# Two experts' weights in one transfer, and a ring of eight buffers in place of nine

## The chip, the cores and the metric

The kernel runs on one NeuronCore of a Trainium2 chip. The metric is the device time of one execution in microseconds (us), the median of several runs. The profile is one execution, recorded by the hardware profiler.

## The reference, cut to what matters

Two transformer blocks run one after the other on 512 tokens of width 1024, in float32. The first ends in a mixture of experts; it is the part that the change touches:

```python
N_EXPERTS = 64; TOP_K = 2; D_EXPERT = 512; D_MODEL = 1024
...
gates = g_p * e_p / jnp.sum(e_p, axis=-1, keepdims=True)
expert = g_idx * EXPERTS_PER_GROUP + e_idx
...
def expert_block(args):
    xb, e = args
    hdn = jax.nn.silu(xb @ w_gate[e]) * (xb @ w_up[e])
    return hdn @ w_down[e]
...
out = jnp.zeros((n_tok + 1, D), f32).at[slot_tok].add(ys.astype(f32) * slot_gate[:, None])[:n_tok]
```

Each token goes to two of 64 experts. Every expert has three matrices (gate, up, down) of 1024 x 512 float32 values, 2 MB each, so all experts together are 192 matrices, about 403 MB, and each is read once.

## The kernel before, in words

The program is a row of stages, each a block in which the five engines run their own instruction streams and wait for each other's semaphores. In the order of time they are the first mixer (`first_mixer`), the routing (`route`), the experts (`experts`), the sum over a token's two experts (`combine`), and then the second block with its own mixer and its retrieval of single-neuron experts (`peer`), which takes more than half of the time.

`experts` takes the 64 experts in 32 pairs. An expert has 64 slots for tokens, and a pair fills the 128 columns of TensorE's output: half 0 is the first expert, half 1 the second. For each pair q TensorE does this (lines 1236 to 1245): `into` with the gate matrices, `into` with the up matrices, `turn_tokens` (the transposes of the next pair's tokens), `turn_hidden` (the transposes of the hidden values) and `down`. ScalarE takes the SiLU, VectorE multiplies and copies, and GpSimd (POOL) gathers the tokens of a pair by an indirect DMA and scatters its results to HBM (`expert_rows`).

The weights come through a ring of `MOE_RING` = 9 buffers of 2 MB (line 45). Matrix n of the order gate, gate, up, up, down, down, and then the next pair, goes to buffer n % 9. Eight buffers are one tensor (`ffn1w_w` in the profile); the ninth is `core.w.rows` (`sb_rows`), which earlier stages use for other things (lines 1411 and 1412). Each buffer has a semaphore `landed[n]`, which rises by 16 with each transfer.

Two places issue weights, both on SyncE's queue (SPq):

- in `route`, before the experts start (lines 860 to 867): the first eight matrices at once; then, for each of four groups of tokens, the wait for the scaled rows and their store to HBM (`token_rows`); then the wait for all four stores, and the ninth matrix, since its buffer held those rows;
- in `experts` (lines 1187 to 1189): for each further matrix the wait until the phase that read its buffer is over (`used[kind]`, raised once per pair by the last matmul of the gate, up or down phase), and its transfer.

On TensorE, `into` (line 1112) and `down` (line 1130) wait for the two buffers of their pair, one semaphore each, before the first matmul. With nine buffers a pair's two buffers are neighbours or lie at the two ends of the ring:

```python
def slots_of(q, kind):
    return [(6 * q + 2 * kind + half) % RING for half in range(2)]
```

Experts with more tokens than slots would be served by a loop after the 32 pairs (`spilled`), which reads buffers 0 to 5. With the given inputs it does not run.

Of the kernel before, what the change touches and what calls it, by code (L numbers as in the profile page):

```python
# [22 lines left out]
P = 128  # L23
D = 1024
KD = D // P
# [14 lines left out]
N_GROUPS, PER_GROUP, D_EXPERT = 8, 8, 512  # L40
# [1 line left out]
KE = D_EXPERT // P  # L42
SLOTS = 64
SPILL = (2 * SEQ - 1) // SLOTS
MOE_RING = 9
MOE_BLOCKS = N_EXPERTS + SPILL + 1
EMPTY = 4 * SEQ

# [4 lines left out]
RING = 10  # L53
# [745 lines left out]
def route(core, A, y, wr, landed, gathered, T_rows, gates, block_tok, spill):  # L799
# [6 lines left out]
    with core.stage("route") as st:  # L806
# [14 lines left out]
        slf, slots, su, sf = st.sb("slf", [P, W]), st.sb("slots", [P, W], U32), st.sb("su", [P, 2, W], U32), st.sb("sf", [P, 2, W])  # L821
# [25 lines left out]
        source = expert_rows_of(A)  # L847
# [4 lines left out]
        with nc.Block() as block:  # L852
            @block.sync
            def _(sp):
                for dst, src in ((router, "w_router"), (bias, "b_router"), (tri, "before"), (io, "iota128"), (tok, "places")):
                    sp.dma_start(dst[:], A[src]).then_inc(loaded, 16)
                for m in range(U, KD):
                    sp.wait_ge(w_used[m % U], turns + m // U)
                    sp.dma_start(w_tile[:, m % U], A["w_out"][m]).then_inc(w_ready[m % U], 16)
                for n in range(MOE_RING - 1):  # L860
                    sp.dma_start(wr[n], source[n % 6 // 2][2 * (n // 6) + n % 2]).then_inc(landed[n], 16)
                for i in range(NT):
                    sp.wait_ge(scaled, i + 1)
                    sp.dma_start(T_rows[i * P:(i + 1) * P], rows[:, i]).then_inc(saved, 16)
                sp.wait_ge(saved, 16 * NT)
                last = MOE_RING - 1
                sp.dma_start(wr[last], source[last % 6 // 2][2 * (last // 6) + last % 2]).then_inc(landed[last], 16)

            @block.tensor
            def _(pe):  # L870
# [202 lines left out]
def expert_rows_of(A):  # L1073

    return (A["w_gate"].rearrange("e p k f -> e p (k f)"), A["w_up"].rearrange("e p k f -> e p (k f)"),
            A["w_down"].rearrange("e p k f -> e p (k f)"))


def experts(core, A, wr, landed, gathered, work, T_rows, Y_rows, block_tok, spill):

    nc, ps, ident = core.nc, core.psum, core.ident
    F, RING, PAIRS = D_EXPERT, MOE_RING, N_EXPERTS // 2
    S2 = 2 * SLOTS
    GATE, UP, DOWN = 0, 1, 2
    gain = core.vec[:, VEC["ffn_dims"]]
    source = expert_rows_of(A)
    uses = PAIRS * 6
    with core.stage("moe") as st:
# [10 lines left out]
                                         "gpool", "gpe"))  # L1099

        def weights(slot, k, width, c0, n):
            return wr[slot][:, k * width + c0:k * width + c0 + n]

        def turn_tokens(pe, u, n, wait):
            pe.wait_ge(gathered[u], wait)
            pe.wait_ge(x_ready, n)
            pe.sem_inc(gate_pe, 1)
            for k in range(KD):
                last = nc.tensor.transpose(ps[:, k // 4, (k % 4) * S2:(k % 4 + 1) * S2], xg[:, u, k::KD], ident[:])
            last.then_inc(turned, 1)  # L1110

        def into(pe, kind, bank, u, slots, waits):
            for half in range(2):
                pe.wait_ge(landed[slots[half]], waits[half])
            for k in range(KD):
                for half in range(2):
                    r = slice(SLOTS * half, SLOTS * half + SLOTS)
                    last = nc.tensor.matmul(ps[r, bank], xT[:, u, k, r], weights(slots[half], k, F, 0, F),  # L1118
                                            start=k == 0, stop=k == KD - 1)
            last.then_inc(used[kind], 1)  # L1120
# [7 lines left out]
            last.then_inc(h_turned, 1)  # L1128

        def down(pe, n, slots, waits):  # L1130
            for half in range(2):
                pe.wait_ge(landed[slots[half]], waits[half])
            pe.wait_ge(h_ready, n + 1)
            pe.wait_ge(yo_ready, 2 * n)
            for b in range(2):
                for k in range(KE):
                    for half in range(2):
                        r = slice(SLOTS * half, SLOTS * half + SLOTS)
                        last = nc.tensor.matmul(ps[r, 6 + b], hT[:, k, r], weights(slots[half], k, D, b * 512, 512),  # L1139
                                                start=k == 0, stop=k == KE - 1)  # L1140
            last.then_inc(used[DOWN], 1)
# [28 lines left out]
        def slots_of(q, kind):  # L1170
            return [(6 * q + 2 * kind + half) % RING for half in range(2)]

        def waits_of(q, kind):
            return [16 * ((6 * q + 2 * kind + half) // RING + 1) for half in range(2)]
        SPILLS = (SPILL + 1) // 2
        EACH = uses // RING

        def spilled(engine, body):
            n_spill = engine.value_load(spill[0:1, SPILL + 1:SPILL + 2], min_val=0, max_val=SPILL + 1)
            with engine.Fori(0, SPILLS) as b:  # L1180
                with engine.If(n_spill > b * 2):
                    body(b)

        with nc.Block() as block:
            @block.sync
            def _(sp):
                for n in range(RING, uses):
                    sp.wait_ge(used[(n - RING) % 6 // 2], (n - RING) // 6 + 1)
                    sp.dma_start(wr[n % RING], source[n % 6 // 2][2 * (n // 6) + n % 2]).then_inc(landed[n % RING], 16)

                def body(b):
                    for half in range(2):
                        e = sp.value_load(spill[0:1, slice_of(b * 2 + half)], min_val=0, max_val=N_EXPERTS - 1)
                        for kind in range(3):
                            sp.wait_ge(used[kind], b + PAIRS)
                            sp.dma_start(wr[2 * kind + half], source[kind][e]).then_inc(landed[2 * kind + half], 16)
                spilled(sp, body)

            @block.gpsimd
# [34 lines left out]
            @block.tensor  # L1234
            def _(pe):
                turn_tokens(pe, 0, 0, 16)
                for q in range(PAIRS):
                    pe.wait_ge(x_ready, q + 1)
                    pe.wait_ge(hd_ready, q)
                    into(pe, GATE, 2, q % 2, slots_of(q, GATE), waits_of(q, GATE))  # L1240
                    into(pe, UP, 3, q % 2, slots_of(q, UP), waits_of(q, UP))
                    if q + 1 < PAIRS:
                        turn_tokens(pe, (q + 1) % 2, q + 1, 16 * ((q + 1) // 2 + 1))
                    turn_hidden(pe, q)
                    down(pe, q, slots_of(q, DOWN), waits_of(q, DOWN))

                def body(b):
                    waits = [(b + EACH + 1) * 16] * 2
                    turn_tokens(pe, 0, b + PAIRS, (b + PAIRS // 2 + 1) * 16)
                    pe.wait_ge(x_ready, b + PAIRS + 1)  # L1250
                    pe.wait_ge(hd_ready, b + PAIRS)
                    into(pe, GATE, 2, 0, (0, 1), waits)
                    into(pe, UP, 3, 0, (2, 3), waits)
                    turn_hidden(pe, b + PAIRS)
                    down(pe, b + PAIRS, (4, 5), waits)
                spilled(pe, body)
# [28 lines left out]
def slice_of(n):  # L1285
    return bass.ds(n, 1)
# [114 lines left out]
def first_block(core, A):  # L1401
    nc = core.nc
    T_rows = nc.dram_tensor("token_rows", (SEQ, D), F32, kind="Internal").ap()
    Y_rows = nc.dram_tensor("expert_rows", (2 * SEQ, D), F32, kind="Internal").ap()
    with core.stage("ffn1") as st:
        y = core.y
        gates = st.sb("gates", [P, 2, NT])
        block_tok, spill = st.sb("block_tok", [2 * SLOTS, MOE_BLOCKS // 2, 2], U32), st.sb("spill", [1, SPILL + 2], U32)
        first_mixer(core, A, y)
        with core.stage("ffn1w") as s2:  # L1410
            ring = s2.sb("w", [P, MOE_RING - 1, KD * D_EXPERT])
            wr = [ring[:, n] for n in range(MOE_RING - 1)] + [core.w.rows[:].rearrange("p k c -> p (k c)")]
            landed = [s2.sem(f"landed{n}") for n in range(MOE_RING)]
            gathered = [s2.sem(f"gathered{u}") for u in range(2)]
            route(core, A, y, wr, landed, gathered, T_rows, gates, block_tok, spill)
            experts(core, A, wr, landed, gathered, y, T_rows, Y_rows, block_tok, spill)
        combine(core, A, Y_rows, gates)
# [1101 lines left out]
```

## Time and profile before

| what | value |
|---|---|
| three runs | 3166.19, 3173.21, 3176.14 us; median 3173.21 us |
| the profiled execution | 3166.64 us |
| its span in the profile | 3164.8 us (1.84 us lie around it) |
| busy: TensorE matmul, weight load | 2715.8 us (86%), 1397.1 us (44%) |
| busy: VectorE, ScalarE, GpSimd | 1352.4 us (43%), 583.7 us (18%), 719.7 us (23%) |
| moved by DMA | 1043.30 MB, mean 330 GB/s |
| weights of the experts in use | first gate matmul at 369.74 us, last down phase from 1322.20 us |

The busy times are sums over the whole span, and the stages have different limits, so they say little about one stage. A share of DMA is the mean busy share of the core's 16 DMA engines: 1.00 means that all of them always had a packet. One transfer is spread over the 16 engines, and its semaphore has its full count when the last of them is through. The time "to landing" runs from the issue to that moment. In the timeline of a queue, several issues in a row are merged into one row, whose duration then holds the waits between them.

### The profile page before, as it was taken

The page shows a single profiled execution, that of the slowest core. Times are in us where ns is not written, and L with a number is a line of the kernel's source. Part 1 is how long each engine was busy: PE and PEld are TensorE (multiplying, and loading weights), DVE is VectorE, ACT ScalarE, POOL GpSimd, SP SyncE. Part 2 cuts the span into 40 slices and gives each one's busy share as a digit, 9 for nine tenths or more (in the row PEclk, how much of TensorE's full clock was granted, in tenths as well). Part 3 has the DMA queues.
Part 4 walks back from the last instruction along what each step waited for, and adds up shares of the span by engine and source line. Part 5 has one row for each costly group of instructions (what it writes and reads, how often), then busy time and mean ns, then how long its engine had stood idle before and what let it go on. Part 6 is the DMA issues. An engine that isn't in the chain of part 4 may idle for free. (4 is left out here: it accounts for less than half of the span.)

```text
span 3164.8 us, 27344 instructions
## 1 busy us (share of the span) xinstructions
PE 2715.8 (86%) x9860; PEld 1397.1 (44%) x9860; DVE 1352.4 (43%) x3244; ACT 583.7 (18%) x1349; POOL 719.7 (23%) x622
## 2 busy tenths in 40 slices
PE   8999697887878887669999899999788788788787
PEld 5755333333333333244558756665344344343332
DVE  2162300000000000055422566676777777777774
ACT  2132100000000000012101123222322322222222
POOL 0000010000000000001440144444344344444442
PEclk9899799999999899979999999999999899999889
DMA  4003699999999999531114599999999999999997
GB/s 145 27 20 121 262 425 426 427 426 426 427 426 420 421 417 419 232 129 41 61 47 161 201 426 426 426 425 414 418 424 427 407 423 426 427 426 417 416 422 328
DMA packets 137126, 1043.30 MB, mean 330 GB/s; under 512 B 21840, under 2 KB 22816, under 8 KB 46496
## 3 DMA queue, kind: packets, MB, share of 16 engines
q0 software_dynamic: 82944, 545.32, 41.3%
q1 hardware_dynamic: 54048, 496.24, 38.3%
q8 instruction: 79, 1.29, 0.2%
q14 instruction: 55, 0.45, 0.0%
HBM read 1045.67 MB, written 20.97 MB: 337 GB/s over the span
## 5 line engine op out<-in xcount | busy, mean ns | idle before, releaser
L2150 PE MATMUL psum<-peer_ring,peer_diag 128*128 128x512 f32 x2048 | 966.7, 626 | 174.0 <-ACT peer_diag L2204 173.6
L2019 POOL DMA_INDIRECT peer_ring<-in_peer_uv,peer_pick x512 | 574.3, 1122 | 932.6 <-PE psum L2150 738.1
L2310 DVE CUSTOM_DVE_ANT_0 peer_ring<-peer_ring,sb_rows 128x1024 f32<-128x1024 f32 x512 | 625.2, 1225 | 362.8 <-DMA peer_ring<-in_peer_uv,peer_pick 354.0
L2150 PEld LDWEIGHTS psum<-peer_ring,peer_diag 128*128 128x128 f32 x2048 | 400.7, 200 | 700.9 <-issue 444.1
L1118 PE MATMUL psum<-ffn1w_w,sb_y 128*64 128x512 f32 x1872 | 504.6, 649 | 96.1 <-DMA ffn1w_w<-in_w_up 51.9
L1163 DVE TENSOR_TENSOR sb_y<-psum,sb_y 128x512 f32<-128x512 f32 x32 | 22.1, 692 | 874.9 <-ACT sb_y L1146 874.9
L1118 PEld LDWEIGHTS psum<-ffn1w_w,sb_y 128*64 128x64 f32 x1872 | 174.6, 149 | 362.1 <-issue 360.4
L2204 ACT ACTIVATE peer_diag<-sb_ident,peer_mix 128x128 f32<-128x128 f32 x512 | 177.5, 394 | 667.2 <-DVE peer_mix L2320 661.2
L1139 PE MATMUL psum<-ffn1w_w,moe_hT 128*64 128x512 f32 x864 | 226.4, 594 | 35.7 <-DVE moe_hT L1168 35.7
L1513 PE MATMUL psum<-sb_y,sb_tiles 128*128 128x512 f32 (+1 forms) x640 | 227.7, 514 | 19.2 <-PEq L104 18.5
L1211 POOL DMA_INDIRECT expert_rows<-sb_tiles,ffn_block_tok x32 | 32.2, 1005 | 891.4 <-ACT sb_tiles L1152 891.4
L1513 PEld LDWEIGHTS psum<-sb_y,sb_tiles 128*128 128x128 f32 x640 | 121.6, 192 | 114.1 <-issue 105.6
L1139 PEld LDWEIGHTS psum<-ffn1w_w,moe_hT 128*64 128x64 f32 x864 | 79.2, 137 | 155.7 <-issue 155.7
L1146 ACT ACTIVATE sb_y<-psum 128x512 f32<-128x512 f32 x32 | 19.1, 597 | 594.4 <-PE psum L1118 594.4
L1118 PE MATMUL psum<-sb_rows,sb_y 128*64 128x512 f32 x176 | 88.1, 659 | 27.4 <-DMA ffn1w_w<-in_w_up 27.4
L2038 PE MATMUL psum<-sb_y,sb_tiles 128*128 128x256 f32 x480 | 108.2, 379 | 0.0
L2197 ACT ACTIVATE peer_acts<-peer_dots 128x2 f32<-128x2 f32 x256 | 52.1, 203 | 299.1 <-DVE peer_dots L2310 299.0
L2038 PEld LDWEIGHTS psum<-sb_y,sb_tiles 128*128 128x128 f32 x480 | 91.0, 190 | 22.9 <-issue 12.0
L324 PE MATMUL psum<-mix_xn,sb_tiles 128*128 128x264 f32 x384 | 91.0, 398 | 7.4 <-DVE mix_xn L674 4.4
L1152 ACT ACTIVATE sb_tiles<-psum 128x512 f32<-128x512 f32 x64 | 34.7, 595 | 314.6 <-PE psum L1139 314.6
L324 PEld LDWEIGHTS psum<-mix_xn,sb_tiles 128*128 128x128 f32 x384 | 74.4, 196 | 23.3 <-issue 9.9
L1748 POOL TENSOR_TENSOR mix_K<-mix_z,mix_F 128x2048 f32<-128x2048 f32 x6 | 35.6, 5926 | 190.0 <-DVEq L1825 125.0
(421 smaller groups left out, 2420.3 us busy)
## 6 DMA issues: line engine op xcount, KB each, us to landing
ffn1w_w<-in_w_gate SPq DMA_DIRECT2D x64, 2048.0 KB, 33.1
ffn1w_w<-in_w_down SPq DMA_DIRECT2D x54, 2048.0 KB, 35.7
ffn1w_w<-in_w_up SPq DMA_DIRECT2D x53, 2048.0 KB, 33.9
sb_rows<-in_w_up SPq DMA_DIRECT2D x11, 2048.0 KB, 36.5
sb_tiles<-in_w_in2b SPq DMA_DIRECT2D x44, 512.0 KB, 3.4
sb_rows<-in_w_down SPq DMA_DIRECT2D x10, 2048.0 KB, 32.2
sb_tiles<-in_w_query SPq DMA_DIRECT2D x30, 512.0 KB, 7.8
sb_tiles<-in_w_out SPq DMA_DIRECT2D x24, 512.0 KB, 3.4
```

What stands on the lines that cost most here:

```text
L324: last = nc.tensor.matmul(ps[:, bank(name) + half, 0:HALF], w_tile[:, n % U, k], xn[:, k, c], start=k == 0, stop=k == KD - 1)
L1118: last = nc.tensor.matmul(ps[r, bank], xT[:, u, k, r], weights(slots[half], k, F, 0, F), start=k == 0, stop=k == KD - 1)
L1139: last = nc.tensor.matmul(ps[r, 6 + b], hT[:, k, r], weights(slots[half], k, D, b * 512, 512), start=k == 0, stop=k == KE - 1)
L1152: act.activation(yo[:, u, b * 512:(b + 1) * 512], ps[:, 6 + b], ACT.Copy).then_inc(yo_ready, 1)
L1513: last = nc.tensor.matmul(ps[:, bank_of(n), 0:width], w_tile[:, n % U, c], xn[:, c, 0:width], start=c == 0, stop=c == KD - 1)
L1748: pool.tensor_tensor(K[:, n % 2], k, F[:, n % 2], ALU.mult).then_inc(kl, 1)
L2019: pool.indirect_dma_start(out=ring[:, slot], out_offset=None, in_=A["peer_uv"], in_offset=bass.IndirectOffsetOnAxis(ap=pick[:, i, j:j + 1] ...
L2038: last = nc.tensor.matmul(ps[:, 4, side * HT:(side + 1) * HT], core.w.tiles[:, u, k], hn[:, k, half * HT:(half + 1) * HT], start=k == 0, s ...
L2150: last = nc.tensor.matmul(ps[:, BANK[i] + c], diag[:, b % DIAGS, x], ring[:, slot, D + 512 * c:D + 512 * (c + 1)], start=False, stop=end, ...
L2197: act.activation(acts[:, b % DIAGS], dots[:, i, j:j + BATCH], ACT.Gelu).then_inc(gelued, 1)
L2204: act.activation(diag[:, b % DIAGS, x], ident[:], ACT.Copy, scale=mix[:, b % DIAGS, x:x + 1]).then_inc(diagonal, 1)
L2310: dve.tensor_tensor_reduce(ring[:, n % RING, 0:D], ring[:, n % RING, 0:D], hr[:, i], 1.0, 0.0, ALU.mult, ALU.add, dots[:, i, j + x:j + x + ...
```

## The change

A pair's two matrices of a kind now come in one transfer of 4 MB, from two neighbouring experts into two neighbouring buffers. The ring has eight buffers, all in one tensor; `core.w.rows` is no longer part of it. There are four semaphores, one for each pair of buffers. In `route` four such transfers are issued and no later one; in `experts` each wait on `used[kind]` is followed by one transfer instead of standing ahead of each of two. `into` and `down` wait for one semaphore. The loop for overfull experts has its waits adjusted.

```diff
-MOE_RING = 9
+MOE_RING = 8
...
-                for n in range(MOE_RING - 1):
-                    sp.dma_start(wr[n], source[n % 6 // 2][2 * (n // 6) + n % 2]).then_inc(landed[n], 16)
+                for n in range(0, MOE_RING, 2):
+                    e = 2 * (n // 6)
+                    sp.dma_start(wr[:, n:n + 2], source[n % 6 // 2][e:e + 2].rearrange("e p f -> p e f")).then_inc(landed[n // 2], 16)
                 for i in range(NT):
                     sp.wait_ge(scaled, i + 1)
                     sp.dma_start(T_rows[i * P:(i + 1) * P], rows[:, i]).then_inc(saved, 16)
                 sp.wait_ge(saved, 16 * NT)
-                last = MOE_RING - 1
-                sp.dma_start(wr[last], source[last % 6 // 2][2 * (last // 6) + last % 2]).then_inc(landed[last], 16)
...
         def into(pe, kind, bank, u, slots, waits):
-            for half in range(2):
-                pe.wait_ge(landed[slots[half]], waits[half])
+            pe.wait_ge(landed[slots[0] // 2], waits)
...
         def waits_of(q, kind):
-            return [16 * ((6 * q + 2 * kind + half) // RING + 1) for half in range(2)]
+            return 16 * ((6 * q + 2 * kind) // RING + 1)
...
-                for n in range(RING, uses):
+                for n in range(RING, uses, 2):
+                    e = 2 * (n // 6)
                     sp.wait_ge(used[(n - RING) % 6 // 2], (n - RING) // 6 + 1)
-                    sp.dma_start(wr[n % RING], source[n % 6 // 2][2 * (n // 6) + n % 2]).then_inc(landed[n % RING], 16)
+                    sp.dma_start(wr[:, n % RING:n % RING + 2], source[n % 6 // 2][e:e + 2].rearrange("e p f -> p e f")
+                                 ).then_inc(landed[n % RING // 2], 16)
...
-            ring = s2.sb("w", [P, MOE_RING - 1, KD * D_EXPERT])
-            wr = [ring[:, n] for n in range(MOE_RING - 1)] + [core.w.rows[:].rearrange("p k c -> p (k c)")]
-            landed = [s2.sem(f"landed{n}") for n in range(MOE_RING)]
+            wr = s2.sb("w", [P, MOE_RING, KD * D_EXPERT])
+            landed = [s2.sem(f"landed{n}") for n in range(MOE_RING // 2)]
```

The issue order on SyncE, from the last instructions of `route` (the weights of the first pairs, the token rows) into the loop of `experts`. `moe_gate`, `moe_up` and `moe_down` are the semaphores `used`, `route_sv` is `saved`. Before:

```order
L861 DMA ffn1w_w<-in_w_gate 128x4096 x2
L861 DMA ffn1w_w<-in_w_up 128x4096 x2
L861 DMA ffn1w_w<-in_w_down 128x4096 x2
L861 DMA ffn1w_w<-in_w_gate 128x4096 x2
L864 DMA token_rows<-sb_rows 128x1024 [waits route_scaled] x4
L867 DMA sb_rows<-in_w_up 128x4096 [waits route_sv]
L852 UNCONDITIONAL_BRANCH
L1185 UNCONDITIONAL_BRANCH [waits barrier_Pool_Activation_PE_DVE_SP_release]
L1189 DMA ffn1w_w<-in_w_up 128x4096 [waits moe_gate]
L1189 DMA ffn1w_w<-in_w_down 128x4096 [waits moe_gate]
L1189 DMA ffn1w_w<-in_w_down 128x4096 [waits moe_up]
L1189 DMA ffn1w_w<-in_w_gate 128x4096 [waits moe_up]
```

And with the change:

```order
L862 DMA ffn1w_w<-in_w_gate 128x2x4096
L862 DMA ffn1w_w<-in_w_up 128x2x4096
L862 DMA ffn1w_w<-in_w_down 128x2x4096
L862 DMA ffn1w_w<-in_w_gate 128x2x4096
L865 DMA token_rows<-sb_rows 128x1024 [waits route_scaled] x4
L852 UNCONDITIONAL_BRANCH [waits route_sv]
L1182 UNCONDITIONAL_BRANCH [waits barrier_Pool_Activation_PE_DVE_SP_release]
L1187 DMA ffn1w_w<-in_w_up 128x2x4096 [waits moe_gate]
L1187 DMA ffn1w_w<-in_w_down 128x2x4096 [waits moe_up]
L1187 DMA ffn1w_w<-in_w_gate 128x2x4096 [waits moe_down]
```

The transfer at line 867 is gone and the wait for the stored rows stands at the end of the block. In the loop each phase that ends releases one transfer: before, the two after the gate phase belonged to two kinds (the second half of an up pair and the first of a down pair); now they are one pair.

On TensorE, the second down phase's neighbours: the end of pair 0 (`down`) and the beginning of pair 1 (`into` with gate, then up). Before:

```order
L1139 MATMUL psum<-ffn1w_w,moe_hT 64x512 [waits moe_hT,moe_yo,ffn1w_landed5,ffn1w_landed4]
L1139 MATMUL psum<-ffn1w_w,moe_hT 64x512 x15
L1118 MATMUL psum<-ffn1w_w,sb_y 64x512 [waits ffn1w_landed6,ffn1w_landed7,moe_hd,moe_xT]
L1118 MATMUL psum<-ffn1w_w,sb_y 64x512 x15
L1118 MATMUL psum<-sb_rows,sb_y 64x512 [waits ffn1w_landed0,ffn1w_landed8]
L1118 MATMUL psum<-ffn1w_w,sb_y 64x512
```

And with the change:

```order
L1136 MATMUL psum<-ffn1w_w,moe_hT 64x512 [waits moe_yo,moe_hT,ffn1w_landed2]
L1136 MATMUL psum<-ffn1w_w,moe_hT 64x512 x15
L1116 MATMUL psum<-ffn1w_w,sb_y 64x512 [waits ffn1w_landed3,moe_hd,moe_xT]
L1116 MATMUL psum<-ffn1w_w,sb_y 64x512 x15
L1116 MATMUL psum<-ffn1w_w,sb_y 64x512 [waits ffn1w_landed0]
L1116 MATMUL psum<-ffn1w_w,sb_y 64x512 x15
```

The matmuls and their order are the same. Each phase waits for one landing semaphore in place of two, and no matmul reads `sb_rows` any more.

## Rows read from the trace of the kernel before

**Rows 1.** The page: DMA share in 40 slices, their GB/s, gate transfers.

```profile
DMA  4003699999999999531114599999999999999997
GB/s 145 27 20 121 262 425 426 427 426 426 427 426 420 421 417 419 232 129 41 61 47 161 201 426 426 426 425 414 418 424 427 407 423 426 427 426 417 416 422 328
...
ffn1w_w<-in_w_gate SPq DMA_DIRECT2D x64, 2048.0 KB, 33.1
```

**Rows 2.** Stretches: length, busy PE, PEld, DVE, ACT, POOL, PE clock, DMA share, GB/s.

```profile
379.30:600.00 220.70, 189.20 (x856) 77.22 (x854) 19.36 (x24) 13.46 (x24) 16.18 (x16) 0.96 1.00 423
600.00:920.00 320.00, 255.04 (x1129) 101.53 (x1126) 24.30 (x31) 17.42 (x31) 20.24 (x20) 0.95 1.01 426
920.00:1298.00 378.00, 308.35 (x1323) 122.04 (x1324) 31.38 (x39) 20.19 (x36) 23.29 (x23) 0.92 1.00 420
1298.00:1312.00 14.00, 10.34 (x50) 3.76 (x48) 0.00 (x0) 1.08 (x2) 0.99 (x1) 1.00 0.48 203
```

**Rows 3.** Waits, 369 to 1330 us: us in total, times, longest.

```profile
PE psum L1118 <- DMA ffn1w_w<-in_w_up: 79.3, 28, 3.6
PE psum L1118 <- DMA ffn1w_w<-in_w_gate: 42.8, 22, 3.9
```

**Rows 4.** Timeline of SyncE's queue, the start: start us, duration us.

```profile
298.06 0.91 SPq L861 DMA_DIRECT2D ffn1w_w<-in_w_gate  x2
...
347.11 0.33 SPq L867 DMA_DIRECT2D sb_rows<-in_w_up  x1
379.33 0.33 SPq L1189 DMA_DIRECT2D ffn1w_w<-in_w_up  x1
```

**Rows 5.** DMA issues 347 to 356 us (last: us to landing), and stretches.

```profile
sb_rows<-in_w_up SPq DMA_DIRECT2D x1, 2048.0 KB, 8.1
...
347.00:356.00 9.00, 0.42 (x3) 0.23 (x2) 8.04 (x21) 0.00 (x0) 0.00 (x0) 0.69 0.64 233
356.00:361.00 5.00, 3.57 (x16) 3.35 (x16) 1.22 (x7) 0.00 (x0) 0.01 (x1) 0.50 0.00 0
361.00:364.00 3.00, 0.00 (x0) 0.00 (x0) 2.83 (x6) 0.00 (x0) 2.13 (x2) 0.50 0.19 48
364.00:379.00 15.00, 11.20 (x40) 4.46 (x42) 1.35 (x2) 1.28 (x1) 0.99 (x1) 0.64 0.07 20
```

**Rows 6.** Timeline, the first pair starts; in brackets idle before and releaser.

```profile
360.99 1.16 POOL L1068 DMA_INDIRECT sb_tiles<-token_rows,ffn_block_tok  x1 [46.00 <-DVE ffn_block_tok L1044]
...
366.48 1.94 PE L1109 MATMUL psum<-sb_ident,sb_tiles 128*128 128x128 f32 x8 [6.92 <-PEq L852]
...
369.74 16.41 PE L1118 MATMUL psum<-ffn1w_w,sb_y 128*64 128x512 f32 x64 [1.32 <-DVE sb_y L1157]
```

**Rows 7.** DMA packets and queue share, 305 to 330 us, then 2820 to 2900.

```profile
DMA packets 748, 10.76 MB, mean 431 GB/s; under 512 B 91, under 2 KB 91, under 8 KB 91
...
q1 hardware_dynamic: 748, 10.76, 100.7%
...
DMA packets 4653, 33.92 MB, mean 424 GB/s; under 512 B 514, under 2 KB 514, under 8 KB 514
...
q0 software_dynamic: 4650, 33.88, 100.9%
```

**Rows 8.** Timeline of SyncE's queue, mid-stage: start us, duration us.

```profile
580.58 0.33 SPq L1189 DMA_DIRECT2D sb_rows<-in_w_down  x1
...
1093.05 13.21 SPq L1189 DMA_DIRECT2D ffn1w_w<-in_w_down  x2
...
1229.48 0.33 SPq L1189 DMA_DIRECT2D sb_rows<-in_w_down  x1
```

**Rows 9.** Timeline of TensorE, the last pair's up and down phases.

```profile
1311.91 0.61 PE L1118 MATMUL psum<-sb_rows,sb_y 128*64 128x512 f32 x1 [3.29 <-DMA ffn1w_w<-in_w_up]
...
1322.20 7.09 PE L1139 MATMUL psum<-ffn1w_w,moe_hT 128*64 128x512 f32 x32 [0.98 <-DVE moe_hT L1168]
```

**Rows 10.** The stretch in which the experts' results are read back.

```profile
1343.00:1351.00 8.00, 2.43 (x10) 2.03 (x11) 4.68 (x6) 0.00 (x0) 0.00 (x0) 0.50 1.02 416
```

More of the change, by code:

```diff
@@ L1101, in weights @@
         def weights(slot, k, width, c0, n):
-            return wr[slot][:, k * width + c0:k * width + c0 + n]
+            return wr[:, slot, k * width + c0:k * width + c0 + n]
         def turn_tokens(pe, u, n, wait):
@@ L1130, in down @@
         def down(pe, n, slots, waits):
-            for half in range(2):
-                pe.wait_ge(landed[slots[half]], waits[half])
+            pe.wait_ge(landed[slots[0] // 2], waits)
             pe.wait_ge(h_ready, n + 1)
@@ L1195, in body @@
                             sp.wait_ge(used[kind], b + PAIRS)
-                            sp.dma_start(wr[2 * kind + half], source[kind][e]).then_inc(landed[2 * kind + half], 16)
+                            sp.dma_start(wr[:, 2 * kind + half], source[kind][e]).then_inc(landed[kind], 16)
                 spilled(sp, body)
@@ L1247, in body @@
                 def body(b):
-                    waits = [(b + EACH + 1) * 16] * 2
+                    waits = b * 32 + 16 * EACH + 32
                     turn_tokens(pe, 0, b + PAIRS, (b + PAIRS // 2 + 1) * 16)
```

## The prediction

> **What bounds the kernel now.** Start with the slices of the page [rows 1]: the DMA row stands at 9 from slice 5 to slice 15, at 416 to 427 GB/s, while the experts run. The change touches that stage alone, so the next view is the table of stretches [rows 2]. From 379.30 to 1298 us the 16 DMA engines are busy for a share of 1.00 to 1.01 of the time. TensorE is busy for 189.20 of 220.70, 255.04 of 320 and 308.35 of 378 us, which is 80 to 86%. So the transfers set the pace and TensorE waits for them. The waits say the same [rows 3]: its matmuls waited 79.3 us for "up" and 42.8 us for "gate" weights.
>
> The reader should also see how the stage ends. In 1298 to 1312 the DMA share is 0.48 [rows 2], yet at 1311.91 TensorE still starts late, on a DMA [rows 9]. Some engines have run out of work while others still bring weights; the last of these are used at 1322.20 [rows 9], 24 us after the share fell, about five buffers' time. A transfer has landed only when its slowest engine is through, so the slowest engine's total work sets the end. Its pace is in the queue's timeline [rows 8]: the same kind of issue (an odd "down" into the ninth buffer) recurs every 18 transfers, at 580.58 and at 1229.48 us with seven such steps between, so 126 transfers take 648.90 us, 5.15 us for each 2 MB. The mean over all engines, at 426 GB/s [rows 2], is 2.097 MB / 426 = 4.92 us. The difference is what this engine carries besides weights: token gathers and scatters.
>
> How it starts decides the sign. The first eight transfers are issued from 298.06 us on [rows 4]. The ninth is issued only at 347.11, after the token rows are saved, and lands 8.1 us later, at 355.2 [rows 5]. SyncE's next weights go out at 379.33 us, when the first gate phase has freed its buffers. Between 347 and 379 us the DMA engines have almost nothing else to do (shares of 0.64, 0.00, 0.19 and 0.07) [rows 5]. So the ninth buffer is 2 MB brought in idle time.
>
> **The change part by part.**
>
> *One buffer fewer.* Of 192 matrices (64 experts, the page counts x64 gate transfers [rows 1]) nine, now eight, are there before the experts start. After 379.33 us 183 had to come, now 184. From there to the end the slowest engine has no gap, so the additional matrix lengthens the stage by its own time. Bounds: 2.097 / 431 = 4.87 us at the rate of the stretch with weights alone [rows 7], and 5.15 us at the slowest engine's whole pace [rows 8]. I take 4.92 us, the mean rate of rows 2, because the gathers, which make the 5.15, do not grow. **+4.9 us.**
>
> *What the removed transfer frees at the start.* The gather of tokens is issued at 360.99 us, released by a VectorE table and not by a DMA, 5.8 us after the ninth transfer landed; TensorE begins at 366.48 on the end of the stage before, and at 369.74 on VectorE [rows 6]. The removed transfer stands ahead of none of these. The wait for the saved token rows stays on SyncE, where it now only ends the stage. **0.**
>
> *Half as many transfers.* The bytes and the 16 KB runs stay the same. Each transfer also ends with one small packet on each of the 16 engines: in the stretch 305 to 330, 91 of 748 packets are under 512 B [rows 7]. What is saved is that packet. Its price comes from two stretches with different packet sizes [rows 7]. Let a be the time of a packet whatever its size, b the time of a byte. The expert rows of the second block give 4650 a + 33.88 MB b = 1.009 x 16 x 80 us; the weights give 748 a + 10.76 MB b = 1.007 x 16 x 25 us. This solves to a = 0.010 us, an estimate, since packets over the edge of a window can move either right side by a few us; 0 and 0.02 are its ends. After 379.33 us 183 transfers become 92, so 91 x 0.010 = **-0.9 us**, bounds 0 and -1.8. Before that time the engines have spare time anyway.
>
> *Issue.* An issue takes SyncE 0.33 us [rows 4]. For twice the rows it may take twice that. It counts once, at 379.33, when the queue is empty; later issues are hidden by the queue. 0 to +0.4; I take 0, as the engines start on the first rows.
>
> *One wait instead of two.* Before, the second half always landed last, and the phase waited for both halves; now it waits for the pair's one semaphore, which comes at the same time. Both buffers were freed by one phase already. Queued behind the wait on TensorE is that phase alone, and ScalarE and VectorE behind it, as before. **0.**
>
> *Less in flight.* When a pair lands, the next two pairs are already issued whatever TensorE does; the third was issued when it finished the phase before. Two pairs are 4 x 5.15 = 20.6 us of work for the slowest engine. The longest stretch between releases that the queue shows is about 13.2 us [rows 8], so this engine does not run dry. The fast ones do, a little sooner than now, which costs nothing, because they do not set the end.
>
> The sum is +4.9 - 0.9 = **+4.0 us**, with ends 4.87 - 1.8 = +3.1 and 5.15 + 0.4 = +5.5. What follows the start of the last down phase at 1322.20 [rows 9] moves along unchanged. The profiled execution took 3166.64 us, so it would take 3170.6. That execution was 6.6 us below the median of the runs, 3173.21; on that scale the forecast is **3177 us**, 0.13% more.
>
> **A rule against it.** The change reads, for each partition, 16 KB from one expert and 16 KB from the next, 2 MB further on. The Trainium skill, "DMA: Bandwidth & Descriptors", section "Latency and other measured facts", reports copies whose rows lie 2 MiB apart at 164 GB/s, where closer rows run faster. By that figure 184 matrices, 386 MB, would take 2353 us instead of 943, an estimate from that page. Its case has every partition at that pitch; here partitions stay 16 KB apart and only neighbours in a pair are 2 MB apart. No run so far reads weights this way. The nearest row is the read of the experts' results at 1343 us, two halves that lie 2 MB apart, with 416 GB/s [rows 10].
>
> **The rivals.**
>
> *Alternating between two experts slows the reads (slower, 0.09).* For it: those 416 GB/s are 2.3% under 426. At that rate the 943 us from 379.3 to the last down phase at 1322.2 grow by 22 us: 3177 + 22 = 3199. It decides from a loss of 0.6% on, 5.5 us, since 4 + 5.5 is 0.3%. Against: that read has 4 KB packets, and with a and b from above (b = 36.7 us per MB and engine) a 4 KB packet takes 0.150 + 0.010 us, which is 408 GB/s on 16 engines; the row needs no other reason. The engines already are up to five buffers apart, so they read from several experts now.
>
> *The ring of four pairs runs dry (slower, 0.04).* The point is a hold by TensorE of more than 20.6 us. Each us beyond it, once in each of 32 pairs, would cost 32 us: 3209. Against it stand the 13.2 us of rows 8.
>
> *Larger transfers run faster (faster, 0.07).* If the stage rose from about 423 GB/s [rows 2] to the 431 of weights alone [rows 7], 919 us would shrink by 17: 3177 - 17 = 3160. Against: the packets fill 1.00 to 1.01 of the engines' time already, so no gap between transfers is left to close. The same page, section "Anatomy of one DMA", gives a transfer 2.0 us plus its bytes; 91 fewer would save 182 us by it. The row does not bear this out: queued transfers follow each other every 5.15 us on the slowest engine, of which the bytes are 4.87.
>
> *The lost prefetch costs nothing (no change, 0.05).* If the slowest engine gets slack at the start, for instance because the experts begin earlier without the ninth load, only the -0.9 is left: 3172.
>
> **How the numbers follow.** The forecast has 0.75. Its own spread is 3176 to 3179, but the three runs reach from 7.0 us below their median to 2.9 above. A measurement of this kernel can tell about 0.3%, 9.5 us, from no change. Out of the forecast's 0.75 about 0.07 come out beyond +9.5 by scatter and 0.01 beyond -9.5. Slower: 0.09 + 0.04 + 0.07 = 0.20. Faster: 0.07 + 0.01 = 0.08. Within 0.3%: 0.67 + 0.05 = 0.72. The range is 3168 to 3187: the forecast with the scatter of the runs on both sides, the fourth rival, and the near half of the first.
>
> **What would show it.** Right: no weight transfer between 338 and 379 us; the first 4 MB of the loop still issued near 379 us; a DMA share near 1.00 up to about 1300 us, at 420 to 427 GB/s; issues that lie 18 matrices apart separated by 92 to 93 us; the last down phase near 1326 instead of 1322.20 us; from there on the same distances. Wrong: a rate under 420 GB/s throughout (first rival); stretches with a DMA share clearly under 1 in mid-stage (second); a rate of 430 and an end before 1315 (third); experts that start before 365 us (fourth).

## The result, and the profile after

| | before | changed |
|---|---|---|
| median of 20 runs each | 3170.67 us | 3176.23 us |
| ratio, 95% interval | | 1.0017 [1.0011, 1.0023] |
| the profiled execution | 3166.64 us | 3179.17 us |

The change costs 5.4 us, between 3.5 and 7.3, about 0.17%. The forecast was +4.0.

The two profiled executions lie 12.5 us apart, so they must be cut before they are compared. Two rows of SyncE's queue in the changed kernel (start us, duration us):

```profile
302.89 0.43 SPq L862 DMA_DIRECT2D ffn1w_w<-in_w_gate  x1
384.37 0.38 SPq L1187 DMA_DIRECT2D ffn1w_w<-in_w_up  x1
```

The first weights go out at 302.89 us, not at 298.06 [rows 4]. Those 4.8 us arose in stages that the change does not touch (last section). From the first weights to the first release the distance is the same in both, 81.5 and 81.3 us. So the stage is measured from the first release, 379.33 before and 384.37 now. Its stretches now (columns as in [rows 2]):

```profile
347.00:356.00 9.00, 4.31 (x16) 3.95 (x16) 6.55 (x24) 0.33 (x2) 0.00 (x0) 0.50 0.29 118
356.00:361.00 5.00, 0.29 (x1) 0.29 (x2) 4.29 (x10) 0.00 (x0) 0.00 (x0) 0.50 0.00 0
600.00:920.00 320.00, 259.71 (x1126) 97.56 (x1122) 24.20 (x30) 17.93 (x32) 22.36 (x22) 0.93 1.01 425
920.00:1298.00 378.00, 300.07 (x1318) 113.89 (x1320) 29.04 (x36) 20.20 (x36) 23.37 (x23) 0.95 1.00 417
```

After the token rows the DMA engines now stand still until the gather; the ninth matrix is missing there (shares of 0.29 and 0.00 against 0.64 and 0.00 in [rows 5]; the 0.29 is the end of the token rows, which are issued some 5 us later in this execution). In mid-stage they are full at 425 and 417 GB/s, against 426 and 420 [rows 2]. The end, on TensorE:

```profile
1311.82 7.09 PE L1116 MATMUL psum<-ffn1w_w,sb_y 128*64 128x512 f32 x32 [0.90 <-DMA ffn1w_w<-in_w_gate]
1322.10 8.78 PE L1116 MATMUL psum<-ffn1w_w,sb_y 128*64 128x512 f32 x32 [3.19 <-DMA ffn1w_w<-in_w_up]
1333.95 7.09 PE L1136 MATMUL psum<-ffn1w_w,moe_hT 128*64 128x512 f32 x32 [0.83 <-issue]
```

From the first release to the last down phase it is 1333.95 - 384.37 = 949.6 us; before, 1322.20 - 379.33 = 942.9 [rows 4, 9]. Of the 6.7 us between them, 5.15 lie ahead of the last up phase (937.73 against 932.58 us). The rest is that phase itself, 8.78 us here and some 7.1 before: in 1322 to 1328 the granted clock was 0.72 of 2.4 GHz, a mean over both its levels. In the profiles of the experiments the last up phase took between 7.1 and 10.1 us, so a difference of one or two us in the whole stage can be this clock. Whether the change has a part in it is not shown; the runs, with 5.4 us in all, leave little for it.

### The profile page after: what moved, and what is told of

Same layout as the page of the kernel before. It is cut to its first block and busy times, and to the rows that moved or that the text cites. A ratio compares the mean times of both kernels' runs of the same rounds, so it can differ in the third digit from the quotient of the medians.

```text
span 3177.1 us, 27153 instructions
## 1 busy us (share of the span) xinstructions
PE 2712.0 (85%) x9860; PEld 1382.4 (44%) x9860; DVE 1352.1 (43%) x3244; ACT 585.7 (18%) x1349; POOL 717.4 (23%) x622
## 5 line engine op out<-in xcount | busy, mean ns | idle before, releaser
L2148 PE MATMUL psum<-peer_ring,peer_diag 128*128 128x512 f32 x2048 | 954.4, 618 | 177.8 <-ACT peer_diag L2202 177.7
L2017 POOL DMA_INDIRECT peer_ring<-in_peer_uv,peer_pick x512 | 569.6, 1113 | 937.3 <-PE psum L2148 743.5
L2148 PEld LDWEIGHTS psum<-peer_ring,peer_diag 128*128 128x128 f32 x2048 | 394.1, 197 | 699.4 <-issue 431.8
```

What stands on the lines that cost most here:

```text
L2017: pool.indirect_dma_start(out=ring[:, slot], out_offset=None, in_=A["peer_uv"], in_offset=bass.IndirectOffsetOnAxis(ap=pick[:, i, j:j + 1] ...
L2148: last = nc.tensor.matmul(ps[:, BANK[i] + c], diag[:, b % DIAGS, x], ring[:, slot, D + 512 * c:D + 512 * (c + 1)], start=False, stop=end, ...
```

## The experiments

Each ran beside the kernel before, both on the same chip. "us" is (ratio - 1) x 3171, with its interval; two expectations quote earlier runs as differences of medians instead (+17.3 for e3, -15.6 for e9). "To the last up" and "stage" are distances from the first release, to the start of the last up phase and of the last down phase, from one profile each (932.6 and 942.9 us before, 937.7 and 949.6 changed). The first of the two leaves out the last up phase, whose length goes with the clock, and so compares better.

| run | us against before | to the last up | stage |
|---|---|---|---|
| e1_ring8_single | +6.0 [3.2, 8.9] | 939.0 | 949.3 |
| e2_ninth_late | +6.7 [3.8, 9.5] | 937.3 | 947.6 |
| e3_three_pairs_ahead | +17.8 [13.3, 21.9] | 947.0 | 958.9 |
| e4_pairs_kept | +5.1 [2.2, 7.9] | 938.6 | 950.2 |
| e5_spread | -16.5 [-20.9, -12.4] | 916.3 | 928.3 |
| e6_ring6 | +14.6 [10.1, 19.0] | 948.9 | 961.8 |
| e8_kept_up | +2.5 [-0.3, 5.4] | 935.2 | 945.3 |
| e9_kept_up_spread | -16.8 [-20.9, -12.4] | 919.4 | 929.5 |
| e10_halves | +14.0 [9.8, 18.1] | 945.2 | 958.5 |
| e11_pairs_spread | -14.3 [-18.1, -10.1] | 921.3 | 934.4 |
| e12_kept_mid | +1.3 [-1.6, 4.1] | 932.9 | 944.8 |

**Eight buffers without the merging** (e1_ring8_single):

```diff
-MOE_RING = 9
+MOE_RING = 8
...
-                for n in range(MOE_RING - 1):
+                for n in range(MOE_RING):
...
-                last = MOE_RING - 1
-                sp.dma_start(wr[last], ...)
...
```

> Eight buffers, all loaded ahead, but 2 MB transfers with a semaphore each, as before the change. Theory (the lost matrix ahead of the experts is the cost): +4.9 us against before, 184 instead of 183 matrices after the first release; the merging itself is worth -0.9 to 0. Rival M (the 4 MB transfer that alternates between two experts is the cost): 0 us against before.

It takes what the changed kernel takes, 1.0019 against 1.0017, as far as intervals of 2 to 3 us to either side can tell. The transfers of 4 MB are not the cost. Its last up phase, which began 939.0 us after its first release at 378.80:

```profile
1317.82 7.09 PE L1116 MATMUL psum<-ffn1w_w,sb_y 128*64 128x512 f32 x32 [3.29 <-DMA ffn1w_w<-in_w_up]
```

**Nine buffers, the ninth late** (e2_ninth_late): the transfer at line 867 moves into the loop's beginning, behind `sp.wait_ge(used[0], 1)`.

> Nine buffers and 2 MB transfers as before; only the ninth matrix is no longer loaded ahead but issued when the first gate phase is over. The ring is as deep as before. Theory: +4.9 us against before, since 184 matrices come after the first release. Rival D (the depth of the ring is what counts): 0 us, or under 1.

The same cost again with a ring as deep as before: what counts is the matrix that no longer comes in idle time, not the depth.

**A triple dose** (e3_three_pairs_ahead), from the changed kernel:

```diff
-                for n in range(0, MOE_RING, 2):
+                for n in range(0, MOE_RING - 2, 2):
...
+                sp.wait_ge(used[0], 1)
+                sp.dma_start(wr[:, 6:8], source[0][2:4].rearrange("e p f -> p e f")).then_inc(landed[3], 16)
                 for n in range(RING, uses, 2):
```

> The changed kernel with eight buffers in pairs, but only three pairs are loaded ahead; the fourth is issued when the first gate phase is over. The dose is three matrices in place of one. Theory: 3 x 4.9 = +14.7 us against before, less up to 0.9 for the merging, so 13.8 to 14.7, which is 8 to 9 more than the changed kernel. Rivals M and D: as the changed kernel, +5.5, since transfers and ring are the same.

Three matrices cost 17.8 us, 5.9 each, with 13.8 to 14.7 inside the interval; up to the last up phase it is 14.4 us. The price is that of a transfer's time and grows with the count.

**The given-up buffer used once** (e4_pairs_kept): `core.w.rows` gets expert 63's down matrix where line 867 loaded the ninth; the last down phase reads it from there.

> The changed kernel, and the buffer it gave up is used once: the very last matrix (down of the last expert) is loaded into it ahead of the experts, in the time in which the ninth was loaded before, and its pair's last transfer is 2 MB. The matrices after the first release are 183 again. Theory: 0 to -0.9 us against before, so 4.9 less than the changed kernel. Rivals M and D: +4 to +5.5, as the changed kernel.

This missed: +5.1, nothing won. Its end shows why. The stretches (columns as before), then TensorE:

```profile
1316.00:1322.00 6.00, 3.03 (x15) 0.87 (x11) 0.00 (x0) 0.00 (x0) 0.00 (x0) 0.95 0.36 150
1322.00:1328.00 6.00, 5.90 (x22) 1.95 (x24) 0.00 (x0) 0.00 (x0) 0.00 (x0) 0.76 0.07 27
1328.00:1334.00 6.00, 3.50 (x18) 1.34 (x16) 1.38 (x2) 0.60 (x1) 0.00 (x0) 1.00 0.00 0
```

```profile
1322.10 8.42 PE L1119 MATMUL psum<-ffn1w_w,sb_y 128*64 128x512 f32 x32 [3.07 <-DMA ffn1w_w<-in_w_up]
1332.04 0.72 PE L1128 MATMUL psum<-sb_ident,sb_y 128*128 128x128 f32 x4 [1.52 <-DVE sb_y L1165]
1333.74 0.61 PE L1141 MATMUL psum<-ffn1w_w,moe_hT 128*64 128x512 f32 x1 [0.98 <-DVE moe_hT L1170]
```

The DMA engines have stopped by 1328, and the down phase begins only at 1333.74. It does not wait for its weights, but for the chain from the last up pair: up phase, SiLU, product, transposes, copy, 11.6 us in all (10.3 in the kernel before, 1311.91 to 1322.20 [rows 9], where the up phase ran at the full clock). The two matrices of the last down pair take the slowest engine about as long, 2 x 5.15 = 10.3 us, so two paths end together: the last down pair's landing, and the last up pair's landing plus the chain. In the kernel before, the last matrix was issued at 1290.8 us and took 30.8 us to landing, so it landed at 1321.6, 0.6 us ahead of the phase at 1322.20. Keeping the last matrix shortens only the first. The theory had counted the matrices up to the end of the order; those up to the last up pair count as well.

**The kept matrix placed ahead of the last up phase** (e8_kept_up: the second half of the last up pair; e12_kept_mid: expert 33's up matrix).

> As the run that kept the last matrix in the ninth buffer, but what is kept is the second half of the last up pair, whose landing released the end in that run: it came no earlier there, since 182 matrices still stood ahead of it. With this one 181 come up to the last up pair and 183 up to the last down pair, as in the kernel before. Theory: 0 to -0.9 us against before, 4 to 5 less than the changed kernel. Rival (whatever comes in pairs costs 4 us): +4, as in the run that kept the down matrix.

> The changed kernel with a matrix from the middle of the order kept in the ninth buffer from the start (up, expert 33). Every matrix after it comes one place earlier, the last up pair too. Theory: as in the run that kept the last up matrix, 0 to -0.9 us against before; that run measured +2.5 with an interval of 0 to +5. Rival (pairs cost 2 to 5 us of their own): +2.5 to +5 again.

By the runs they are 2.9 and 4.1 us under the changed kernel, and not distinguishable from the kernel before. The ends differ. The last gate and up phases with expert 63's up matrix kept (e8), then the last up and down phases with expert 33's (e12):

```profile
1313.30 7.46 PE L1121 MATMUL psum<-ffn1w_w,sb_y 128*64 128x512 f32 x33
1320.20 0.59 PE L1121 MATMUL psum<-sb_rows,sb_y 128*64 128x512 f32 x1
```

```profile
1311.60 8.78 PE L1121 MATMUL psum<-ffn1w_w,sb_y 128*64 128x512 f32 x32 [3.20 <-DMA ffn1w_w<-in_w_up]
1323.45 8.53 PE L1141 MATMUL psum<-ffn1w_w,moe_hT 128*64 128x512 f32 x32 [0.83 <-issue]
```

With expert 33's matrix kept, the last up phase begins 932.9 us after the first release (378.70), 4.8 us sooner than in the changed kernel and as in the kernel before (932.6). That is the price of the matrix, won back in full; the 1.9 us by which the whole stage is still longer than before is nearly all the slower last up phase, 8.78 us. With expert 63's up matrix kept it is 935.2 us, and the up phase does not wait at all: it follows the gate phase at once. That is a third path, which the theory had left out. Up to the last gate pair 180 matrices come after the first release, one more than before, and a matrix kept behind that pair does not make it land sooner; it landed at 1312.85 (issued at 1282.85, 30.0 us to landing), just ahead of its phase at 1313.30. In the kernel before, this path had 3.3 us to spare (the wait at 1311.91 [rows 9]), less than a matrix, so some 5.15 - 3.3 = 1.9 us must remain; 2.6 did. Neither run shows a cost that pairs keep of their own.

**A ring of three pairs** (e6_ring6: `MOE_RING = 6` in the changed kernel).

> The changed kernel with a ring of six buffers, three pairs, all loaded ahead. Matrices after the first release: 186, as with three of four pairs loaded ahead, which took +17.3 us against before. Theory (depth does not matter, since the slowest engine still always has a pair queued): the same, +14 to +18 us. Rival (a ring with fewer pairs runs dry): clearly more, 10 us and up beyond that; each us of a dry queue in each of 32 pairs would be 32 us.

With three pairs it costs +14.6, no more than three of four pairs loaded ahead, and its DMA share stays at 1.00 from the first release to 1298 us. A shallower ring did not run dry.

**Two transfers for a matrix** (e10_halves): each `dma_start` of weights becomes two, for columns 0 to 2047 and 2048 to 4095.

> The kernel before, with each matrix brought in two transfers of 1 MB (columns 0 to 2047 and 2048 to 4095 of each partition). Per matrix and engine there are 8 data packets more, of 8 KB in place of 16, and one completion packet more. It tests the prediction's price of a packet, 0.010 us: 183 x 9 x 0.010 = +16.5 us against before; with the ends 0 and 0.02 it would be 0 or +33. Rival (a transfer has a fixed cost of its own that is not hidden by the queue, 2.0 us by the Trainium skill): +366 us.

+14.0 over 183 x 9 packets is 0.0085 us for one, between 0.006 and 0.011. That is a mean over the eight data packets and the completion packet; their prices are not told apart.

**Is there a slowest engine, and do the gathers make it?** (e5_spread, on the kernel before):

```diff
+    at = np.arange(P)
+    c["iota_slots"] = np.broadcast_to((at // 32 * 32 + at % 4 * 8 + at % 32 // 4).astype(np.float32), (P, P))
...
-                step(dve.tensor_tensor(low, io[:].unsqueeze(1).to_broadcast([P, W, P]),
+                step(dve.tensor_tensor(low, io_slots[:].unsqueeze(1).to_broadcast([P, W, P]),
```

> The kernel before, with nine buffers and 2 MB transfers; only the place of a slot among the 64 partitions of its half is permuted, so that an expert's first 16 tokens lie in partitions 0, 4, 8 and so on instead of 0 to 15. It tests the step that a slowest DMA engine, held up by the token gathers and scatters, sets the end. Theory: the spread between the engines (24 us at the end of the stage) goes, every engine does the mean, and the stage ends 13 to 20 us earlier: -0.4 to -0.6% against before. Rival (the engines drift for another reason, or the common rate of 426 GB/s is the bound): 0.

-16.5 us, as expected. Its stretches to the end:

```profile
920.00:1298.00 378.00, 305.95 (x1352) 122.03 (x1348) 29.02 (x36) 21.27 (x38) 24.27 (x24) 0.95 1.01 426
1298.00:1304.00 6.00, 3.51 (x12) 1.47 (x14) 0.00 (x0) 0.00 (x0) 0.00 (x0) 0.81 0.92 391
1304.00:1310.00 6.00, 5.27 (x22) 1.68 (x18) 0.06 (x1) 0.60 (x1) 0.00 (x0) 0.90 0.41 175
1310.00:1316.00 6.00, 4.21 (x14) 1.83 (x16) 1.32 (x2) 0.00 (x0) 0.00 (x0) 0.72 0.01 3
```

The same stretches of the kernel before:

```profile
1298.00:1304.00 6.00, 5.64 (x28) 2.09 (x26) 0.00 (x0) 1.08 (x2) 0.91 (x1) 1.00 0.51 216
1304.00:1310.00 6.00, 4.62 (x22) 1.55 (x18) 0.00 (x0) 0.00 (x0) 0.08 (x1) 1.00 0.48 203
1310.00:1316.00 6.00, 4.09 (x20) 1.78 (x22) 0.00 (x0) 0.00 (x0) 0.00 (x0) 1.00 0.34 145
1316.00:1322.00 6.00, 3.72 (x18) 1.42 (x14) 1.38 (x2) 0.60 (x1) 0.00 (x0) 1.00 0.08 36
```

Before, the share falls to a half at 1298 and dies out in steps over some 24 us. With the slots spread it falls within about 10 us, and the rate holds 426 GB/s to the end (420 before [rows 2]). Apart from one small table loaded ahead, nothing but the place of the rows differs. So the gathers and scatters of the first slots of each expert did load some engines more than others, and these set the end. The trace also keeps the sixteen steps of each landing semaphore, one for each engine. Before, the first and the last step of the transfers into buffer 0 lie 0.8 us apart for the first transfer and 23.7 us for the last one, where eight of the steps come within 2 us and seven 12 us or more behind the first. With the slots spread it is 0.7 and 10.4 us: the drift is much smaller, but not gone. Gathers and scatters were moved together, so their shares are not known.

**Both together** (e9_kept_up_spread), **and without the kept matrix** (e11_pairs_spread).

> The changed kernel with both: the last up pair's second half kept in the ninth buffer, and the slots spread over the partitions. Theory: the sum of the two, -13 to -21 us against before, faster than both kernels. Rival (the two do not add up, for instance because the fast engines then run into TensorE's pace): about -5.

> The changed kernel with the slots spread over the partitions, and nothing kept in the ninth buffer. Against the run that had both (-15.6 us) it lacks one matrix ahead of the experts. Theory: 4.9 us behind that run, so -10 to -11 us against before. Rival (with the engines level, or with pairs at all, the kept matrix is worth nothing): -15 to -16.

With both it is -16.8, faster than the kernel before and the changed one, and no better than the spread on nine buffers (3154.82 and 3154.64 us). Without the kept matrix the runs put the difference at 2.5 us, with intervals that cover both the theory and its rival. The stage is 4.9 us longer, but that is not the matrix alone: without it the last up phase took 10.10 us. Up to that phase the difference is 1.9 us (921.3 against 919.4), and some 3.4 if the gate phase ahead of it had not run 1.5 us slow in the run with both. The kept matrix is the last up one again, and the up phase again follows the gate phase at once, so the matrix could not win its whole 4.9 us. The last up phase without the kept matrix, and its first matmul on the kept matrix with both:

```profile
1299.84 10.10 PE L1117 MATMUL psum<-ffn1w_w,sb_y 128*64 128x512 f32 x32 [3.12 <-DMA ffn1w_w<-in_w_up]
1303.85 0.59 PE L1122 MATMUL psum<-sb_rows,sb_y 128*64 128x512 f32 x1
```

## Why the prediction was right, point by point

- **One buffer fewer, +4.9.** Right. It holds without the merging (e1), with nine buffers (e2), and in a triple dose (e3). Up to the last up phase the changed kernel is 5.15 us longer (e1 6.4, e2 4.7, one profile each), and a matrix kept from the middle of the order takes 4.8 of it back (e12). One thing was too simple: the prediction follows one end, the last transfer. Three ends lie within a few us of each other: the last down pair's landing, the chain behind the last up pair (e4), and the last gate pair's landing with the phases behind it (e8). The lost matrix stands ahead of all three, so the sum holds all the same.
- **Nothing is freed at the start.** Right. The gather is issued in the same place: 365.83 us, that is 62.9 us after the first weights, as before (360.99 - 298.06 = 62.9).
- **Half as many transfers, -0.9.** Its unit price agrees as a mean over packets (0.0085 us against 0.010, e10); for the completion packet by itself, which is what the change saves, it is not shown. Its sum is too small to see: e1 and the changed kernel differ by 0.6 us, less than their intervals. In the stretch 305 to 330 us of the changed kernel the small packets are halved, 48 of 725 against 91 of 748 [rows 7]:

```profile
DMA packets 725, 10.83 MB, mean 433 GB/s; under 512 B 48, under 2 KB 48, under 8 KB 69
```

- **Issue, 0.** Right: 0.38 us for 4 MB, 0.33 for 2 MB.
- **Less in flight, 0.** Right (e2, e6). The queue's pace shows it too: in the changed kernel the "down" issues at 592.70 and 1208.44 us have 120 matrices between them, 5.13 us each, against 5.15 [rows 8]:

```profile
592.70 0.37 SPq L1187 DMA_DIRECT2D ffn1w_w<-in_w_down  x1
...
1208.44 0.37 SPq L1187 DMA_DIRECT2D ffn1w_w<-in_w_down  x1
```

- **The slowest engine sets the end.** Right, and tested by itself (e5): with the slots spread, the stage is 14.6 us shorter.
- **The rivals.** Alternating reads: e1 takes that away and gains nothing, and mid-stage runs at 425 GB/s. The rule of the Trainium skill on rows 2 MiB apart ("DMA: Bandwidth & Descriptors", "Latency and other measured facts") does not bite where only the two halves of a pair are that far apart: by its 164 GB/s the prediction's estimate was 2353 us, and the stage took 949.6. A larger transfer runs no faster: the changed kernel and e1 differ by 0.6 us, and twice as many transfers (e10) cost 14 us. By the 2.0 us for each in the Trainium skill's "DMA: Bandwidth & Descriptors", "Anatomy of one DMA", 366 us was the estimate. That section gives the figure for transfers that GpSimd issues, and SyncE issues these; and here the next transfer is already queued when one ends, 5.15 us behind it [rows 8] against some 33 us from issue to landing [rows 1]. The ring does not run dry with four pairs, nor with three (e6). The lost prefetch is not free.
- **The signs.** In the changed kernel no weights are issued between 304.9 and 384.37 us; 18 matrices lie 92.4 us apart (18 x 5.13); from the last down phase to the end it is 1843.2 us, 1842.6 before. The rate in 920 to 1298 us, 417 GB/s, is under the forecast's 420 to 427, and e1, without pairs, has the same 417 there. The last down phase comes 2.7 us later than forecast (949.6 against 942.9 + 4.0), of which the slower last up phase is 1.6.

The predicted time, 3177, stood on the first three runs' median; on the 20 runs' median of 3170.67, +4.0 gives 3174.7, 1.6 us under what was measured. So that 3177 came within 1 us of 3176.23 is luck: a median 2.5 us too high made up for a sum 1.6 us too low. The range of 3168 to 3187 holds the time of the unchanged kernel too; it is the experiments that tell this cost from none.

## What to carry to other kernels

In a stage like this one, whose DMA engines never stop, halving the number of transfers won nothing that could be seen, while a buffer that had been filled in idle time and was given up cost its whole transfer, 5 us. Ask of such a stage which DMA engine ends last: traffic by partition (here gathers into the first slots) can load some of the 16 more than others, and spreading those rows was worth three times what the change cost. And count the work up to each of the last waits, not only to the last transfer, before placing what is saved: here a matrix kept from the middle of the order won its whole time, the last down matrix nothing, and the last up matrix a part.

## What the runs showed of the hardware

Small gathers and scatters beside 403 MB of weights put the DMA engines some 24 us apart in a stage of 943 us, and spreading their rows over the partitions brought that down to 10 (e5). And nearly the same code ahead of the experts took two lengths: the first weights went out at 297.5 to 299.6 us in six of the profiles and at 301.9 to 303.4 in seven. The granted clock differs there: in 260 to 280 us it was 1.00 in all six and 0.83 in all seven. The stretch 260 to 300 us before:

```profile
260.00:300.00 40.00, 38.47 (x121) 19.13 (x121) 6.32 (x13) 6.46 (x18) 0.00 (x0) 1.00 0.20 61
```

and in the changed kernel:

```profile
260.00:300.00 40.00, 38.46 (x112) 18.87 (x112) 5.28 (x12) 6.20 (x19) 0.00 (x0) 0.91 0.17 52
```

TensorE is as busy, at 0.91 in place of 1.00 of 2.4 GHz, so part of the time at the lower level of 1.2 GHz, and gets through fewer matmuls (112 against 121). The clock and the length go together in all 13 profiles; what made the clock fall there stays open.
